# One exponential of 1024 columns per scan chunk, fed by exponent passes in consecutive steps

**Profiler page.** One profiled execution on the slowest core, in us unless ns is written; L12 is line 12 of the kernel. 1 busy time (PEld: TensorE's weight loads), 2 busy tenths in 40 slices (PEclk: granted clock), 3 DMA queues, 4 the chain that ended last, 5 costly groups with the idle time before them and its releaser, 6 DMA issues.

```text
span 1061.9 us, 21256 instructions; the slowest of 8 cores (1045.5 to 1061.9 us)
## 1 busy us (share of the span) xinstructions
PE 940.7 (89%) x6362; PEld 470.8 (44%) x6426; DVE 578.7 (54%) x1316; ACT 535.6 (50%) x844; POOL 404.1 (38%) x559
## 2 busy tenths in 40 slices
PE   1568989997988888888887998999999999999998
PEld 0234444444554555555543443444444444444443
DVE  6677776731758667676653216344453536271617
ACT  1687667546979998998965650212111121202020
POOL 8354443413844455444410140323333242415050
PEclk9889999997989998998998998999999999999999
DMA  8956564537313223524399545222222222220007
GB/s 128 187 109 131 111 120 93 97 75 129 116 34 70 63 62 60 97 63 79 62 228 194 139 66 93 40 40 41 40 40 41 40 40 40 36 44 1 1 19 299
DMA packets 123630, 89.48 MB, mean 84 GB/s; under 512 B 87456, under 2 KB 106496, under 8 KB 123520
## 3 DMA queue, kind: packets, MB, share of 16 engines
q1 hardware_dynamic: 105008, 64.56, 26.1%
q0 software_dynamic: 18512, 23.56, 14.8%
HBM read 76.79 MB, written 14.94 MB: 86 GB/s over the span
## 4 chain that ended last, share of the span: by engine, by line
PE 57%; ACT 13%; DVE 11%; issue 10%; DMA 5%; SPq 2%; POOL 1%; DVEq 1%; ACTq 0%; POOLq 0%
PE p_ps_o L1357 20%; ACT s_PT L1001 10%; PE p_ps_u L1242 10%; PE p_ps_t L1242 10%; PE p_ps_l L830 4%; PE p_psB L345 2%; PE p_ps_o L1276 2%; PE p_ps_o L1278 2%; DMA xsc<-s_xst 2%; PE p_psB L355 1%; DMA s_wup<-w_up 1%; PE p_ps_o L842 1%; DVE s_state L1059 1%; DMA s_xin<-x 1%; DVE s_state L1061 1%
## 5 line engine op out<-in xcount | busy, mean ns | idle before, releaser
L1373 DVE TENSOR_TENSOR s_x<-s_x,p_ps_o 128x512 f32<-128x512 f32 x256 | 175.5, 688 | 222.7 <-PE p_ps_o L1357 222.4
L1001 ACT ACTIVATE s_PT<-p_ps_l 128x1024 bf16<-128x1024 f32 x256 | 250.5, 1023 | 25.4 <-PE p_ps_l L830 23.1
L1357 PE MATMUL p_ps_o<-s_wdn,s_actT 128*128 128x512 bf16 x1004 | 223.7, 382 | 5.1 <-DVE s_x L1373 4.1
L1258 POOL TENSOR_TENSOR s_actT<-s_rl 128x512 bf16<-128x512 bf16 x128 | 133.9, 1047 | 180.1 <-ACT s_rl L1249 175.2
L830 PE MATMUL p_ps_l<-s_QT,s_KT 96*128 96x512 bf16 x512 | 160.8, 397 | 30.8 <-ACT s_PT L1001 27.1
L1249 ACT ACTIVATE s_rl<-p_ps_u 128x512 bf16<-128x512 f32 x64 | 38.2, 596 | 266.5 <-PE p_ps_u L1242 266.5
L1357 PEld LDWEIGHTS p_ps_o<-s_wdn,s_actT 128*128 128x128 bf16 x1024 | 100.6, 98 | 126.8 <-issue 7.5
L842 PEld LDWEIGHTS p_ps_o<-s_Vt,s_PT 128*128 128x128 bf16 x2048 | 101.3, 100 | 68.7 <-issue 13.4
L1242 PE MATMUL p_ps_t<-s_hT,s_wup 128*128 128x512 bf16 x502 | 115.4, 379 | 0.5
L1242 PE MATMUL p_ps_u<-s_hT,s_wup 128*128 128x512 bf16 x502 | 115.2, 379 | 0.5
L842 PE MATMUL p_ps_o<-s_Vt,s_PT 128*128 128x65 bf16 x2048 | 109.1, 197 | 1.6 <-issue 0.9
(11 more groups left out here) (208 smaller groups left out, 1301.0 us busy)
## 6 DMA issues: line engine op xcount, KB each, us to landing
s_xin<-x SPq DMA_DIRECT2D x16, 512.0 KB, 4.3
s_accb<-accd SPq DMA_DIRECT2D x32, 256.0 KB
s_xt<-x SPq DMA_DIRECT2D x16, 512.0 KB, 5.6
s_wup<-w_up POOLq DMA_DIRECT2D x8, 1024.0 KB, 9.5
s_wdn<-w_dn POOLq DMA_DIRECT2D x8, 1024.0 KB, 8.1
out<-s_x SPq DMA_DIRECT2D x16, 512.0 KB, 2.7
xsc<-s_xst SPq DMA_DIRECT2D x24, 128.0 KB, 3.7
s_wX<-w_in POOLq DMA_DIRECT2D x8, 256.0 KB, 19.4
```

The source lines that it names most:

```text
L1001: A.activation(PT[i % NPT][:], ps_l[i % NPL][:], AF.Exp, scale=96 ** -0.5).then_inc(a_E, 1)
L1258: G.tensor_tensor(actT[:, fc, tb_ * 512:(tb_ + 1) * 512], rl[iu % 2][:], rl[iu % 2][:], ALU.mult).then_inc(g_act, 1)
L1357: ins = T.matmul(psD[n % 4], lhsT=actT[:, fc, tk(t)], rhs=wdn[sl][:, fc, cs], start=fc == 0, stop=fc == 3)
L1373: V.tensor_tensor(x1[:, t, cs], x1[:, t, cs], psD[n % 4], ALU.add).then_inc(v_acc, 1)
```

**Starting point.**

| | before |
|---|---|
| time, median of 3 (lowest to highest) | 1058.76 us (1056.93 to 1140.95) |
| the profiled execution: its own time | 1062.93 us |
| its span on the slowest core (the others) | 1061.9 us (1045.5 to 1061.9) |
| granted TensorE clock, die 0 and die 1 | 0.970 and 0.967 of full speed |
| whole span, busy: PE, DVE, ACT, POOL | 89%, 54%, 50%, 38% |
| attention with scan, 400 to 450 us, of 50 us: PE, DVE, ACT, POOL | 42.43, 34.84, 44.90, 25.57 us |
| the same, 450 to 500 us | 42.51, 36.34, 45.66, 24.89 us |

**Reference program.**

```python
def ssd_scan(x, dt, a, bmat, cmat):          # heads in 2 groups g of r = 4
    a_cs = jnp.cumsum(da, axis=-1)           # da = dt * a, per chunk
    seg = a_cs[..., :, None] - a_cs[..., None, :]
    decay_in = jnp.exp(jnp.where(lower, seg, -jnp.inf))          # 128 x 128 per head
    cb = jnp.einsum('bclgn,bcsgn->bcgls', cm, bm)
    y_diag = jnp.einsum('bcgls,bcgrls,bcsgrp->bclgrp', cb, decay_in, xdt)
    ...
    y_off = jnp.einsum('bclgn,bcgrpn,bcgrl->bclgrp', cm, prev, jnp.exp(a_cs))
```

**Modification.**

`zu` becomes one buffer of eight heads, and `Et` too, in place of two of four. The second group's `ex` product goes from 1 step after the chunk's base step to 2 steps ahead of it, and its `z_op` from 2 steps after to 1 step ahead. ScalarE takes one exponential of 1024 columns at the step in which it took the first of two with 512.

```diff
@@ -688,8 +688,8 @@
             exR = [sbb(f"exR{i}", [128, 4, 128], BF16) for i in range(2)]
             acp = sbb("acp", [128, 3, 128], BF16)
             acr = sbb("acr", [128, 2, 128])
-            zu = sbb("zu", [128, 4, 128])
-            Et = [sbb(f"Et{i}", [128, 4, 128], BF16) for i in range(2)]
+            zu = sbb("zu", [128, 8, 128])
+            Et = sbb("Et", [128, 8, 128], BF16)
             Mt = [sbb(f"Mt{i}", [128, 2, 4, 128], BF16) for i in range(2)]
             PT = [sbb(f"PT{i}", [128, 1024], BF16) for i in range(NPT)]
             cbm = sbb("cbm", [128, 2, 2, 128], BF16)
@@ -736,7 +736,7 @@
                     yield "yof", c2
                 if c3 is not None:
                     yield "yob", c3
-                for g, off in ((0, -3), (1, 1)):
+                for g, off in ((0, -3), (1, -2)):
                     c4 = at_(step, B0 + off, P, NT)
                     if c4 is not None:
                         yield "ex", 2 * c4 + g
@@ -1005,14 +1005,12 @@
                         A.wait_ge(v_tmp5, 1)
                         A.activation(tmp5, tmp5, AF.Exp)
                         A.activation(fl(cdec), ps_W[:, 256:512], AF.Exp).then_inc(a_set5, 1)
-                    for g, off in ((0, 1), (1, 5)):
-                        c = at_(step, B0 + off, P, NT)
-                        if c is not None:
-                            n = 2 * c + g
-                            A.wait_ge(v_W, widx["ex", n] + 1)
-                            if n >= 2:
-                                A.wait_ge(v_M, n - 1)
-                            A.activation(Et[n % 2][:], zu[:], AF.Exp).then_inc(a_Ez, 1)
+                    c = at_(step, B0 + 1, P, NT)
+                    if c is not None:
+                        A.wait_ge(v_W, widx["ex", 2 * c + 1] + 1)
+                        if c > 0:
+                            A.wait_ge(v_M, 2 * c)
+                        A.activation(Et[:], zu[:], AF.Exp).then_inc(a_Ez, 1)
                     c = at_(step, B0 + P + 8, P, NT)
                     if c is not None:
                         A.wait_ge(v_sq, c + 1)
@@ -1064,21 +1062,21 @@
                         n = 2 * c + g
                         V.wait_ge(p_W, widx["ex", n] + 1)
                         V.wait_ge(d_acc[n % 2], 48 * (n // 2 + 1))
-                        if n > 0:
-                            V.wait_ge(a_Ez, n)
+                        if c > 0:
+                            V.wait_ge(a_Ez, c)
                         for hl in range(4):
-                            ins = V.scalar_tensor_tensor(zu[:, hl, :], accb[n % 2][:, hl, :], acs[:, 0, c, 4 * g + hl:4 * g + hl + 1],
+                            ins = V.scalar_tensor_tensor(zu[:, 4 * g + hl, :], accb[n % 2][:, hl, :], acs[:, 0, c, 4 * g + hl:4 * g + hl + 1],
                                                          ps_W[:, tk(hl)], ALU.subtract, ALU.min)
                         ins.then_inc(v_W, 1)
 
                     def m_op(c, g):
                         n = 2 * c + g
-                        V.wait_ge(a_Ez, n + 1)
+                        V.wait_ge(a_Ez, c + 1)
                         if g == 0:
                             V.wait_ge(v_W, widx["cb", c] + 1)
                         if n >= 2:
                             V.wait_ge(p_y, n - 1)
-                        V.tensor_tensor(Mt[n % 2][:], bc(Et[n % 2][:].rearrange("p h l -> p (h l)"), 2, 1, [128, 2, 512]).rearrange("p d (h l) -> p d h l", l=128),
+                        V.tensor_tensor(Mt[n % 2][:], bc(Et[:, 4 * g:4 * g + 4, :].rearrange("p h l -> p (h l)"), 2, 1, [128, 2, 512]).rearrange("p d (h l) -> p d h l", l=128),
                                         cbm[:, :, g, :].unsqueeze(2).to_broadcast([128, 2, 4, 128]), ALU.mult).then_inc(v_M, 1)
 
                     m = at_(step, B1 + 1, 2, 15)
@@ -1102,7 +1100,6 @@
                         V.tensor_tensor(ya[c % 2][:], ya[c % 2][:], ps_Y[:], ALU.add).then_inc(v_y1, 1)
                     c = at_(step, B0 + 2, P, NT)
                     if c is not None:
-                        z_op(c, 1)
                         m_op(c, 0)
                     c = at_(step, B0 + 4, P, 15)
                     if c is not None:
@@ -1134,6 +1131,9 @@
                     c = at_(step, B0 - 2, P, NT)
                     if c is not None:
                         z_op(c, 0)
+                    c = at_(step, B0 - 1, P, NT)
+                    if c is not None:
+                        z_op(c, 1)
                     if step == N_IT - 2:
                         for i, w_, col_ in ((0, woA, C_GATT), (1, woS, C_GSSM)):
                             V.wait_ge(d_wo[i], 16)
```

**Forecast.** The prediction took ScalarE's attention exponentials to bound the kernel where the change acts. It added 8 us of new idle ScalarE and subtracted 1.6 us saved: 1058.8 + 8 - 1.6 = 1065.2 us, range 1055 to 1074.

**After the run.** The kernel now needs 2.7% more time.

The changed kernel takes 1084.62 us (median, 1083.51 to 1085.13 over 4 runs) where the kernel before takes 1057.85 us in the same comparison. The ratio of undisturbed runs is 1.0267, 95% interval 1.0249 to 1.0285: slower by 27 us.

A forecast was written before the change was run, and what follows sets the result against it.

The forecast's parts named there:

- ScalarE sets the pace: Between 300 and 520 us attention exponentials stand back to back; ScalarE waited for logits only 14 times, 13.8 us in all.
- 0.9 us in each chunk: Idle ScalarE in the kernel before, read from its 13.8 us of waits for logits, per chunk of 13 steps.
- the merged exponential saves 0.10 us per chunk: On ScalarE, one exponential of 1024 columns replaces two of 512: 1.04 - 0.94 us per chunk, 1.6 us for 16 chunks.
- the change tightens the chain `ex`, `ex`, `cb` on the one buffer: Three consecutive steps use ps_W; TensorE stands about 0.5 us before the second ex, some 0.2 us before cb.
- 0.5 us of new idle ScalarE per chunk: In the attention stage, ScalarE runs short of logits tiles while TensorE stands at ps_W: 8 us in all.
- The turn: On ps_W, from the start of an ex to the end of its four VectorE passes: 1.76 us.
- the stored logits tile: ScalarE's one spare tile; in 3.5 us it can consume 3.7 tiles and gets two new ones plus what was stored.
- The way to the other side: Stored logits cover the stalls and two steps without ex let TensorE run ahead: 4.6 us of waits go, giving 1052.6 us.

**Why the prediction was wrong.**

The main cause of the 27 us is the new order of the uses of one PSUM buffer. The changed kernel fills `ps_W` in three consecutive steps, with the two `ex` products (the differences of one head group each) and `cb` (the product the masks are applied to), and VectorE drains it in between. Each turn takes about 1.9 to 2.0 us, while a step of attention is paced at 0.94 us by ScalarE. TensorE, which takes its products in order, stood 0.85 us at the second `ex` and 0.38 us at `cb` in an undisturbed chunk (granted clock 1.00 and no attention normalisation in it), and the logits behind them came late; the chunk grew from 14.00 to 15.77 us. With the three uses two steps apart and all else of the change kept, the kernel took 1064.8 us in place of 1084.6. With the two exponentials restored but the steps left consecutive, it took 1085.8 us.

Point by point:

- That ScalarE sets the pace: right. Its waits for logits grew from 13.8 to 34.1 us, and its busy time stayed. But the 13.8 us before are not 0.9 us in each chunk, as they were read: on core 4 they stand in a few places (302 to 309, 338, 409 to 415, 433 and 484 to 491 us), and the undisturbed chunks have no listed wait.
- That the merged exponential saves 0.10 us per chunk, 1.6 us in all: not realised. The chunk is 15.77 us with one exponential against 15.75 us with two, at the same waits of 1.33 and 0.32 us; the seven attention exponentials behind the long one take 6.67 us, beside the two short ones 6.56. The start-to-start distance does fall, from two of 0.52 us to one of 0.95 us (510.41 to 511.36 us in the chunk on core 7). The Trainium skill, "ScalarE: Activation LUTs", section "What ACT_TABLE_LOAD costs", says that an activation with immediate scale and bias takes 186 ns plus 0.833 ns a column and that neighbours overlap by 93 ns; as an estimate from that page this is 0.52 and 0.95 us for 512 and 1024 columns, and the trace agrees.
- That the change tightens the chain `ex`, `ex`, `cb` on the one buffer, that TensorE waits there and that ScalarE starves: the mechanism was right.
- The step that failed is the term "0.5 us of new idle ScalarE per chunk", 8 us in all. It measured 1.33 + 0.32 = 1.65 us in an undisturbed chunk, and the chunk grew from 14.00 to 15.77 us, by 1.77 us; times 15 that is 26.6 us, beside 25.2 us measured from the first to the last scan exponential. Two parts of the term were off. The turn was counted from the product's start to the end of the passes, 1.76 us; the way back to TensorE, 0.26 us, was left out, and TensorE's own work meanwhile took 1.17 us and not 1.24, so it stood 0.85 us and not 0.5 us at the second `ex`, and 0.38 us rather than 0.2 at `cb`. And the stored logits tile was counted as a cushion. It was none: TensorE itself waited 0.61 us for a free logits buffer (until 503.96) just before the chain, since ScalarE reads one of the two while the other is filled. The tile of 503.96 was taken at about 504.67 and that of 505.04 at about 505.61 (502.79 + 2 and 3 x 0.94), so none was in store when TensorE stood from 505.89 on; and from the start of the next logits product (507.40) to the exponential that takes it (508.15) another 0.75 us pass. The second `ex` also puts 0.30 us of TensorE's own work into these steps.
- The way to the other side, that the stored logits cover the stalls and two steps freed of `ex` give time back: it did not occur. Only one step was freed, since the second `ex` left one and entered another. TensorE did wait more for ScalarE (28.3 us between 300 and 545 us on the slowest core, where the kernel before has 23.2), but a lead that two buffers cap cannot be saved up for the next chain.
- Whether the passes' length is what counts was tested alone. With one pass of 0.75 us in place of four that take 1.12 us (three of four heads then get the first head's value subtracted), an undisturbed chunk shrank by 0.74 us, just the two turns' saving, and the kernel took 1069.5 us.

The lower of the two clock levels adds to the loss but does not make it. The mean granted clock from 300 to 540 us did fall, for instance from 0.98 to 0.89 on core 1. A chunk of 15.77 us at 1.00 took 16.86 us where the granted clock was 0.80, so the cores with the lower clock are longer (250.2 us for the 15 chunks on core 1 at 0.89, against 245.3 us on core 5 at 0.94). But 1.77 us per chunk are there with the clock at 1.00. With the shortest of the eight cores taken for each of the 15 distances, the sum is 218.6 us before and 240.8 us after: 22.2 of the 25.2 us. The other 3.0 us are in what the cores lie above that, 4.1 us before and 7.1 us after, mostly in chunks with a lowered clock. As an estimate from these sums, the order of the uses costs some 22 us and the clock some 3.

In the 0.85 us for which TensorE stands at the second `ex`, no logits product starts; the next one comes only behind it, at 507.40. The Trainium skill, "PSUM — Partial Sum Buffer", section "Engine vs sequencer instructions", says that "MATMULs start and complete in program order", and the trace agrees.

Open: the share of each of the two turns in the whole time (with only `cb` two steps later the kernel took 1073.2 us and an undisturbed chunk 15.34 us), and why one exponential with the second passes at their old place (1068.7 us) stays 10 us above the kernel before.

**What to carry to other kernels.**

A buffer that one engine fills and another drains has a turn time: fill, hand over, drain, hand back. Measure it from one fill to the next, the way back too, and place its uses further apart than that; in a list of steps the check is the turn (here 2.0 us) against the step (here 0.94 us). Moved two steps apart, the two `ex` products started 2.1 us apart (509.65 and 511.77 us on core 7), and the wait between them was gone there. A chain shorter for the data is not shorter for the engine that runs in order through it. And a queue of two ready tiles is a cushion only if the producer is not itself held back by that queue when the stall begins.

**What the runs showed of the hardware.**

The hand-overs between TensorE and VectorE were the same in chunk after chunk: 0.61 to 0.65 us from the start of the 512-column product to the first pass where VectorE was free and the clock at its higher level, and 0.25 us from the end of the passes to the next `ex`, 0.15 us to `cb`. One VectorE pass over 512 columns of PSUM in float32 took 0.75 us where four of 128 columns took 1.12 us.

The changed kernel, whose TensorE stands more, was granted the lower clock level in chunks where the kernel before was not: in the fourth to seventh distance between scan exponentials the mean granted clock was 1.00 on all eight cores before, and between 0.79 and 1.00 in the changed kernel. A chunk at 0.80 took 16.86 us where it took 15.77 at 1.00. That the standing is what lowers the clock was not tested.
